# Queries of two heads per product, tokens stationary and weights moving, in a streaming encoder step with a PEER expert mixer

## The chip, the cores and the metric

One core of a Trainium2 chip runs the whole kernel. The metric is the device time of one execution in microseconds. The kernel before was run three times: 3314.46, 3316.83 and 3318.41 us, median 3316.83 us. One further execution was profiled.

## The reference, cut to what matters

The kernel computes one layer for 1024 prompt tokens and 32 sample tokens of width 1024: a first half (adaLN modulation, a combined input projection, a recurrent group and an mLSTM group, an output projection with a residual) and then the PEER mixer, which the change touches:

```python
def block_fn(xb):                       # 128 tokens
    q = (xb @ wq).reshape(128, 8, 256)  # 8 heads, a query of 256 each
    q = q * lax.rsqrt(jnp.mean(q * q, axis=-1, keepdims=True) + EPS)
    s1 = einsum('phd,kd->phk', q[..., :128], k1)   # 128 keys
    s2 = einsum('phd,kd->phk', q[..., 128:], k2)
    v1, i1 = lax.top_k(s1, 16); v2, i2 = lax.top_k(s2, 16)
    cand = (v1[..., :, None] + v2[..., None, :]).reshape(128, 8, 256)
    sv, si = lax.top_k(cand, 16)
    expert = take(i1, si // 16) * 128 + take(i2, si % 16)
    g = softmax(sv)
    act = gelu(einsum('phkd,pd->phk', u[expert], xb))
    return einsum('phk,phkd->pd', g * act, v[expert])
```

Each token so reads 128 rows of `u` and 128 rows of `v`, 4 KB each; everything is float32.

## The kernel before

**Stages.** Until about 550 us the kernel does the first half. Its last part goes over nine row tiles in the order `ORDER` (the sample tile first, then the eight prompt tiles): `turn_y(i)` transposes the gated heads, `project(i, c)` multiplies them with half c of `w_out` (L849; eight products, each 128 x 512), and on VectorE `projected(i, c)` evicts (L1661), `residual(i)` adds the input row (L1669) and `scaled(i)` makes the normalised `h2` (L1677 to L1680). ScalarE's `x1_norm` and `x1_root` (L1160, L1165) stand between the last two.

**PEER.** `tile(t, p, r, rn)` is written once for each engine and called for nine tiles. Inside, it goes over steps h (eight heads of a prompt tile; the 32 sample tokens, laid out for four heads at once, take two steps) and over 16 slots j. The unit of work is the slot: one of the 16 experts that each of 128 tokens chose in a head. There are 1056 slots. For each, GpSimd issues an indirect DMA (L605) that gathers 128 rows of 8 KB (`u` and `v` of an expert side by side, 1 MB) into a place of a ring; VectorE's `dot` (L1814) multiplies `u` with the token and sums; ScalarE's `weight` (L1248 to L1256) makes gelu times gate and a diagonal matrix in one of four buffers; TensorE's `mix` (L930) multiplies the diagonal with `v` into the accumulator, which frees the place (`v_free`). The ring has 8 places and takes in three more in the course of tiles 2, 4 and 6 (`joins`). GpSimd's wait for `v_free` ahead of each gather closes the loop.

**Query and route, two heads ahead.** Beside the slots of step h, the engines work out the experts of the head that `ahead` names, two steps on. TensorE's `query` (L901) comes before slot 0: for each half c, eight products with a 128 x 128 block of the weights as stationary operand and the 128 tokens (`h2T`) moving, so that the query stands with its 256 features on partitions; for head `S_AT` (5) sixteen products more (L908) give the query of the 32 sample tokens for head t. ScalarE's `query` behind slot 0 waits for them (`q_mm`) and makes a copy `qts` (L1215) and the squares `qsq` (L1220). TensorE's `scores` behind slot 2 multiplies `qts` with the keys (L920) and `qsq` with a column of ones (L922), which gives the sum of squares for each token. ScalarE's `norm` (L1233) takes the root. VectorE's `route` steps (L1727 to L1798) follow the dots of slots 6 to 15, one or two behind each, and end in `experts`, which writes the indices `gidx` and signals `idx_ready` to GpSimd. ScalarE's `softmax` (L1238) and VectorE's `gates` (L1804, L1805) make the gates.

**The beginning of PEER** is written out by hand on each engine. TensorE (from L940 on): `turn(0, 0)`, `project(7, 0)`, `turn(0, 1)`, `turn_y(8)`, `query(0, 0)`, the first half of `project(7, 1)`, `scores(0, 0)`, its second half, `project(8, 0)`, `project(8, 1)`, `query(0, 1)`, `scores(0, 1)`, `turn_sample()`, a wait until VectorE has evicted the last projection, and then tile 0. VectorE:

```python
scaled(NT - 3); projected(NT - 2, 0); route(0); projected(NT - 2, 1); residual(NT - 2)
projected(NT - 1, 0); scaled(NT - 2); gates(0, 0); projected(NT - 1, 1); residual(NT - 1)
# tile 0, head 0:  dot 0, dot 1, scaled(NT - 1), route(1), dot 2, ...
```

GpSimd stores the residual of tile i (`store_x1`, L534) up to i = 7, waits for `project(8, 0)` (the ring's first places lie where its weights were) and issues gathers 0 and 1 as soon as the first indices are there; gathers 2 and 3 wait for `project(8, 1)`; gather 4 stands behind `store_x1(8)` and so behind `residual(8)`; gather 7 waits for `h2_ready` of the last tile, which is `scaled(8)`; from gather 8 on each waits for a `mix`. SyncE loads the query weights (L435): heads 0 and 1 once the last numerators are out, heads 2 to 4 and the final norm's weights after the transposes of `turn_y(8)` (`y_tr`), head 5 after `project(7, 1)`, heads 6 and 7 and the modulation row after `scaled(8)`.

Of the kernel before, what the change touches and what calls it, by code (L numbers as in the profile page):

```python
# [13 lines left out]
P = 128  # L14
# [53 lines left out]
def build(nc, A, outs):  # L68
    with ExitStack() as ctx:
# [71 lines left out]
        wq_half = [r[:, 0:8192].rearrange("p (h k n) -> p h k n", h=4, k=KD) for r in (r_vo, r_hT)]  # L141
        wqs = [wq_half[h // 4][:, h % 4] for h in range(HEADS)]
# [21 lines left out]
        qrt, qrs, nsv0, psm, prs, fss, frs = (work(1) for _ in range(7))  # L164
# [69 lines left out]
        c_exp, c_silu = sem("c_exp"), sem("c_silu")  # L234
# [3 lines left out]
        vo_ld, wout_ld = [sem("v_ld"), sem("o_ld")], [sem(f"wout_ld{c}") for c in range(2)]  # L238
# [4 lines left out]
        lam_abs, lam_exp, c8_ready = sem("lam_abs"), sem("lam_exp"), sem("c8_ready")  # L243
# [22 lines left out]
        s_tr, s_ev = sem("s_tr"), sem("s_ev")  # L266
        route_step, gate_step, w_step, fin_step = sem("route_step"), sem("gate_step"), sem("w_step"), sem("fin_step")
# [23 lines left out]
        def number(t, h):  # L291

            return t * HEADS + h

# [65 lines left out]
        def _(sp):  # L360
# [69 lines left out]
            for c in range(2):  # L430
                sp.wait_ge(z_mm, VO + 16 + 2 * c)
                sp.dma_start(wout[:, c], A["w_out"][c].rearrange("p (k n) -> p k n", k=KD)).then_inc(wout_ld[c], 16)

            def load_wq(h):
                sp.dma_start(wqs[h], A["peer_wq"][h].rearrange("p (k n) -> p k n", k=KD)).then_inc(wq_ld[h], 16)  # L435
# [177 lines left out]
        def _(pe):  # L613
# [38 lines left out]
            pe.wait_ge(c_silu, 1)  # L652
# [174 lines left out]
            def project(i, c, ks=range(KD)):  # L827
                t = ORDER[i]
                r = rows(t)
                if i == 0:  # L830
                    pe.wait_ge(wout_ld[0], 16)
                    pe.wait_ge(wout_ld[1], 16)
# [59 lines left out]
            def query(t, h, p):  # L892

                m = number(t, h)
# [8 lines left out]
                if h == S_AT:  # L903
                    if t == 0:
                        pe.wait_ge(s_ev, 1)
                    for c in range(2):
                        for k in range(KD):
                            mm = nc.tensor.matmul(ps[:, 4, 2 * P + c * DEC:2 * P + (c + 1) * DEC],  # L908
                                                  wqs[t][:, k, c * P:(c + 1) * P], h2Ts[:, k, :],
                                                  start=k == 0, stop=k == KD - 1)  # L910
                mm.then_inc(q_mm, 1)

            def scores(t, h):

                m = number(t, h)
                pe.wait_ge(q_sb, m + 2)
                pe.wait_ge(r_cp, m + 1)
                for c in range(2):
                    q = qts[:, c, :] if t < NT - 1 else qs[c][:, h * P:(h + 1) * P]
                    nc.tensor.matmul(ps[:, 5, c * P:(c + 1) * P], q, kTt[:, c, :], start=True, stop=True)  # L920
                for c in range(2):
                    mm = nc.tensor.matmul(ps[:, 6, 0:1], qsq[:, c, :], ones[:, 0:1], start=c == 0, stop=c == 1)  # L922
# [26 lines left out]
            project(NT - 1, 1)  # L949
# [23 lines left out]
        def _(act):  # L973
# [290 lines left out]
            for j in range(2):  # L1264
                turned(0, j, 0, P)
# [719 lines left out]
```

## Time and profile before

| | us |
|---|---|
| median of 3 runs | 3316.83 |
| lowest, highest | 3314.46, 3318.41 |
| the profiled execution, its own time | 3311.17 |
| its span in the trace | 3309.4 |
| mean granted TensorE clock, share of full speed | 0.978 |

The span is what the trace covers, from the first instruction to the last; 1.8 us of the execution's own time lie around it. Busy time is given for each engine: PE is TensorE's products, PEld its weight loads, DVE VectorE, ACT ScalarE, POOL GpSimd, SP SyncE. A product in float32 shows as two records of the trace, a transpose as one, and records overlap: the time that one takes of TensorE is the distance from start to start.

### The profile page before, as it was taken

The page shows a single profiled execution, that of the slowest core. Times are in us where ns is not written, and L with a number is a line of the kernel's source. Part 1 is how long each engine was busy: PE and PEld are TensorE (multiplying, and loading weights), DVE is VectorE, ACT ScalarE, POOL GpSimd, SP SyncE. Part 2 cuts the span into 40 slices and gives each one's busy share as a digit, 9 for nine tenths or more (in the row PEclk, how much of TensorE's full clock was granted, in tenths as well). Part 3 has the DMA queues.
Part 4 walks back from the last instruction along what each step waited for, and adds up shares of the span by engine and source line. Part 5 has one row for each costly group of instructions (what it writes and reads, how often), then busy time and mean ns, then how long its engine had stood idle before and what let it go on. Part 6 is the DMA issues. An engine that isn't in the chain of part 4 may idle for free. (4 is left out here: it accounts for less than half of the span.)

```text
span 3309.4 us, 35627 instructions
## 1 busy us (share of the span) xinstructions
PE 2896.6 (88%) x9454; PEld 1414.1 (43%) x9454; DVE 2231.2 (67%) x5472; ACT 2156.4 (65%) x7216; POOL 1385.8 (42%) x1135
## 2 busy tenths in 40 slices
PE   7999999888888888888898888888888898889876
PEld 5665455444334443444344334343434344434321
DVE  5687265776676667666766676667666766676665
ACT  3332143677776777777777777777777777777775
POOL 0000110445544544545455544554454445544553
PEclk9999999999999999999999999999999999999999
DMA  7232133999999999999999999999999999999997
GB/s 284 86 105 74 30 121 124 371 419 419 419 416 402 419 419 417 409 420 420 419 403 420 420 419 416 420 420 414 401 420 421 419 410 420 420 418 394 421 420 307
DMA packets 170096, 1191.05 MB, mean 360 GB/s; under 512 B 20058, under 2 KB 21498, under 8 KB 30242
## 3 DMA queue, kind: packets, MB, share of 16 engines
q0 software_dynamic: 155808, 1118.53, 82.0%
q1 hardware_dynamic: 14084, 70.23, 5.7%
q8 instruction: 75, 1.23, 0.2%
q14 instruction: 129, 1.06, 0.1%
HBM read 1179.42 MB, written 9.25 MB: 359 GB/s over the span
## 5 line engine op out<-in xcount | busy, mean ns | idle before, releaser
L930 PE MATMUL ps<-r_w,r_yT 128*128 128x512 f32 (+1 forms) x2712 | 1323.7, 624 | 252.4 <-ACT r_yT L1256 250.4
L605 POOL DMA_INDIRECT r_w<-in_peer_uv,gidx x678 | 859.0, 1267 | 881.5 <-PE ps L930 843.0
L1814 DVE SCALAR_TENSOR_TENSOR r_yT<-r_w,r_qk 128x1024 bf16<-128x1024 f32 x678 | 830.6, 1226 | 499.2 <-DMA r_w<-in_peer_uv,gidx 495.8
L930 PEld LDWEIGHTS ps<-r_w,r_yT 128*128 128x128 f32 (+1 forms) x2712 | 487.9, 193 | 1014.1 <-ACT r_yT L1256 595.3
L1248 ACT ACTIVATE mixc<-mixc 128x1 f32<-128x1 f32 x1056 | 208.2, 197 | 465.9 <-DVE r_yT L1814 465.1
L930 PE MATMUL ps<-r_yT 128*128 128x512 f32 (+1 forms) x904 | 444.7, 622 | 71.7 <-ACT r_yT L1256 70.0
L1256 ACT ACTIVATE r_yT<-ident,mixc 128x128 f32<-128x128 f32 x1024 | 411.3, 402 | 33.3
L1252 ACT ACTIVATE mixc<-mixc 128x1 f32<-128x1 f32 x1056 | 408.9, 387 | 35.0
L1251 ACT ACTIVATE mixc<-mixc 128x1 f32<-128x1 f32 x1056 | 408.7, 387 | 33.8
L605 POOL DMA_INDIRECT r_yT<-in_peer_uv,gidx x226 | 293.2, 1297 | 273.3 <-PE ps L930 261.5
L1814 DVE SCALAR_TENSOR_TENSOR r_yT<-r_yT,r_qk 128x1024 bf16<-128x1024 f32 x226 | 276.8, 1226 | 173.7 <-DMA r_yT<-in_peer_uv,gidx 173.1
L930 PE MATMUL ps<-r_qk,r_yT 128*128 128x512 f32 (+1 forms) x608 | 301.4, 621 | 45.5 <-ACT r_yT L1256 44.6
L1250 ACT ACTIVATE mixc<-gate,mixc 128x1 f32<-128x1 f32 x1056 | 296.1, 280 | 0.0
L930 PEld LDWEIGHTS ps<-r_yT 128*128 128x128 f32 (+1 forms) x904 | 160.8, 192 | 315.9 <-ACT r_yT L1256 180.8
L605 POOL DMA_INDIRECT r_qk<-in_peer_uv,gidx x152 | 190.9, 1256 | 189.6 <-PE ps L930 169.7
L1814 DVE SCALAR_TENSOR_TENSOR r_yT<-r_qk 128x1024 bf16<-128x1024 f32 x152 | 186.4, 1226 | 111.5 <-DMA r_qk<-in_peer_uv,gidx 111.3
L702 PE MATMUL ps<-r_hT,r_w 128*128 128x384 f32 (+1 forms) x768 | 232.8, 465 | 2.1 <-DVE r_hT L1420 1.8
L930 PEld LDWEIGHTS ps<-r_qk,r_yT 128*128 128x128 f32 (+1 forms) x608 | 107.6, 191 | 222.5 <-ACT r_yT L1256 129.0
L1249 ACT ACTIVATE mixc<-mixc 128x1 f32<-128x1 f32 x1056 | 198.5, 188 | 0.0
L702 PEld LDWEIGHTS ps<-r_hT,r_w 128*128 128x128 f32 x768 | 147.1, 192 | 86.6 <-issue 6.2
L1215 ACT ACTIVATE r_yT<-ps 128x256 f32<-128x256 f32 x64 | 24.5, 383 | 157.7 <-PE ps L901 113.3
L901 PEld LDWEIGHTS ps<-r_wq,r_hT 128*128 128x128 f32 x1024 | 119.4, 192 | 15.2 <-issue 15.2
(293 smaller groups left out, 2791.9 us busy)
## 6 DMA issues: line engine op xcount, KB each, us to landing
r_w<-in_ada_w SPq DMA_DIRECT2D x18, 1024.0 KB, 5.3
r_w<-in_peer_uv,gidx POOLq DMA_INDIRECT x678, 17.1
r_w<-in_w_lin SPq DMA_DIRECT2D x16, 512.0 KB, 7.2
r_vo<-in_x_prompt SPq DMA_DIRECT2D x8, 512.0 KB, 6.5
r_qk<-in_ada_w SPq DMA_DIRECT2D x2, 2048.0 KB, 16.1
r_w<-in_w_out SPq DMA_DIRECT2D x2, 2048.0 KB, 8.3
r_w<-in_x_prompt SPq DMA_DIRECT2D x8, 512.0 KB, 3.4
x_dram<-r_w POOLq DMA_DIRECT2D x8, 512.0 KB, 3.6
```

The source lines that it names most:

```text
L605: pool.indirect_dma_start(ring[i], None, table, bass.IndirectOffsetOnAxis(gidx_t[:, h, j:j + 1], 0)).then_inc(e_ld[i], 16)
L702: m = nc.tensor.matmul(ps[:, bank, 0:n], wblk[:, nblk % 8, k, :], hT[:, k, c0:c0 + n], start=k == 0, stop=k == KD - 1)
L901: mm = nc.tensor.matmul(ps[:, 4, c * P:(c + 1) * P], wqs[h][:, k, c * P:(c + 1) * P], h2T[:, p, k, :], start=k == 0, stop=k == KD - 1)
L930: mm = nc.tensor.matmul(ps[0:r, 2 * p + c, :], diag[:, j % 4, 0:r], row[:, D + c * 512:D + (c + 1) * 512], start=h == 0 and j == 0, stop=h ...
L1215: nc.scalar.activation(qts[:, :, :], q, ACT.Copy)
L1248: nc.scalar.activation(sq[:, i:i + 1], d, ACT.Square, scale=(TANH_K * GELU_C) ** 0.5)
L1249: nc.scalar.activation(kd[:, i:i + 1], d, ACT.Copy, scale=TANH_K)
L1250: wch.link(nc.scalar.activation(gd[:, i:i + 1], gate_t[:, h, j:j + 1], ACT.Copy, scale=d))
L1251: wch.link(nc.scalar.activation(th[:, i:i + 1], sq[:, i:i + 1], ACT.Tanh, scale=d, bias=kd[:, i:i + 1]))
L1252: wch.link(nc.scalar.activation(wc[:, i:i + 1], th[:, i:i + 1], ACT.Identity, scale=gd[:, i:i + 1], bias=gd[:, i:i + 1]))
L1256: nc.scalar.activation(diag[:, j % 4, 0:r], (ident if r == P else sel32)[:, 0:r], ACT.Copy, scale=wc[:, i:i + 1]).then_inc(dg_ready, 1)
L1814: V.scalar_tensor_tensor(udump[j % 2], ring[i][:, 0:D], 1.0, h2[:, t, :], ALU.mult, ALU.mult, accum_out=dots[:, i:i + 1]).then_inc(dot_don ...
```

## The change

TensorE multiplies a pair of heads at once: eight products with 128 tokens stationary (`h2T`) and 512 weight columns moving, in two parts of four, part 0 ahead of slot 0 and part 1 behind it, at even heads only. The query then stands with tokens on partitions, and is brought back to features on partitions by two transposes (`turn_query`, behind slot 2) between two copies on ScalarE (`qsq` in `query`, now behind slot 3, and `qts` in `turned_query`, behind slot 5). The sum of squares comes from ScalarE's Square with `accum_out` in place of the two products with ones, except in the sample tile. `scores` moves behind slot 4, `norm` behind slot 7, and VectorE's route steps go one slot later, from slot 7 on, with the last four behind slot 15. The sample query becomes a part of its own behind slot 0 (`query_sample`). At the beginning, `turn_y(8)` goes behind the query, the query of head 1 comes with that of head 0, `scores(0, 1)` goes into the middle of `project(8, 1)`, and `route(1)` goes from behind dot 1 to ahead of `projected(8, 1)` and `residual(8)`. The weights of a pair lie interleaved by k and are loaded in halves of four k. Four semaphores become two, and two are new.

```diff
-            def query(t, h, p):
+            def query(t, h, p, part):
                 pe.wait_ge(h2_ev, t * 2 + 2)
-                pe.wait_ge(q_sb, m + 1)
+                pe.wait_ge(q_sb, number(t, h) + 1)
                 if t == 0:
-                    pe.wait_ge(wq_ld[h], 16)
+                    pe.wait_ge(wq_ld[h + part], 16)
-                for c in range(2):
-                    for k in range(KD):
-                        mm = nc.tensor.matmul(ps[:, 4, c * P:(c + 1) * P], wqs[h][:, k, c * P:(c + 1) * P], h2T[:, p, k, :],
-                                              start=k == 0, stop=k == KD - 1)
+                for k in range(4 * part, 4 * part + 4):
+                    mm = nc.tensor.matmul(ps[:, 4, :], h2T[:, p, k, :], wq_pair[h // 2][:, k, :], start=k == 0, stop=k == KD - 1)
+                if part:
+                    mm.then_inc(q_mm, 1)
...
+            def turn_query(t, h):
+                m = number(t, h)
+                pe.wait_ge(q_sb, m + 2)
+                if m:
+                    pe.wait_ge(qt_sb, m)
+                for c in range(2):
+                    mm = nc.tensor.transpose(ps[:, 6, c * P:(c + 1) * P], qsq[:, c, :], ident[:, :])
+                mm.then_inc(qt_tr, 1)
...
-                for c in range(2):
-                    mm = nc.tensor.matmul(ps[:, 6, 0:1], qsq[:, c, :], ones[:, 0:1], start=c == 0, stop=c == 1)
+                if t == NT - 1:
+                    for c in range(2):
+                        mm = nc.tensor.matmul(ps[:, 6, 0:1], qsq[:, c, :], ones[:, 0:1], start=c == 0, stop=c == 1)
...
+            pe.wait_ge(nd_done, NT)
+            query(0, 0, 0, 0)
+            query(0, 0, 0, 1)
             turn_y(NT - 1)
-            pe.wait_ge(nd_done, NT)
-            query(0, 0, 0)
+            pe.wait_ge(o_ev, 2 * (NT - 2) + 1)
+            turn_query(0, 0)
             pe.wait_ge(p_ready, NT)
             project(NT - 2, 1, range(4))
-            pe.wait_ge(o_ev, 2 * (NT - 2) + 1)
             scores(0, 0)
             project(NT - 2, 1, range(4, KD))
             project(NT - 1, 0)
-            project(NT - 1, 1)
-            query(0, 1, 0)
+            turn_query(0, 1)
+            project(NT - 1, 1, range(4))
             scores(0, 1)
+            project(NT - 1, 1, range(4, KD))
...
-                    if ra == P:
-                        query(ta, ha, p if ha >= 2 else 1 - p)
+                    if ra == P and ha % 2 == 0:
+                        query(ta, ha, p if ha >= 2 else 1 - p, 0)
...
                         mix(t, h, p, r, j)
-                        if ra and j == 2:
+                        if ra == P and ha % 2 == 0 and j == 0:
+                            query(ta, ha, p if ha >= 2 else 1 - p, 1)
+                        if ra == P and ha == S_AT and j == 0:
+                            query_sample(ta)
+                        if ra == P and j == 2:
+                            turn_query(ta, ha)
+                        if ra and j == 4:
                             scores(ta, ha)
...
-                act.wait_ge(q_mm, m + 1)
+                act.wait_ge(q_mm, products_of(t, h))
...
-                nc.scalar.activation(qts[:, :, :], q, ACT.Copy)
+                nc.scalar.activation(qts[:, :, :], q, ACT.Square, accum_out=qss)
...
-                nc.scalar.activation(qsq[:, :, :], q, ACT.Square).then_inc(q_sb, 1)
+                nc.scalar.activation(qsq[:, :, :], q, ACT.Copy).then_inc(q_sb, 1)
+
+            def turned_query(t, h):
+                m = number(t, h)
+                act.wait_ge(qt_tr, m + 1)
+                act.wait_ge(q_sb, m + 2)
+                nc.scalar.activation(qts[:, :, :], ps[:, 6, 0:256].rearrange("p (c t) -> p c t", c=2), ACT.Copy).then_inc(qt_sb, 1)
...
+            query(0, 0)
             turned_y(NT - 1)
-            query(0, 0)
+            turned_query(0, 0)
             norm(0)
-            softmax(0)
+            query(0, 1)
             x1_norm(NT - 2)
             x1_root(NT - 2)
+            softmax(0)
+            turned_query(0, 1)
+            norm(1)
             x1_norm(NT - 1)
             x1_root(NT - 1)
-            query(0, 1)
...
             scaled(NT - 2)
             gates(0, 0)
+            route(1)
             projected(NT - 1, 1)
             residual(NT - 1)
...
                     if t == 0 and h == 0:
                         scaled(NT - 1)
-                        route(1)
```

## Rows read from the trace of the kernel before

**Rows 1.** page, busy us (share of the span) xinstructions

```profile
PE 2896.6 (88%) x9454; PEld 1414.1 (43%) x9454; DVE 2231.2 (67%) x5472; ACT 2156.4 (65%) x7216; POOL 1385.8 (42%) x1135
```

**Rows 2.** DMA engines' share and GB/s, last two columns, in chosen stretches

```profile
588.75:609.30 20.55, 17.59 (x100) 12.11 (x98) 15.15 (x42) 11.41 (x26) 9.86 (x10) 1.00 0.97 367
...
1065.00:1070.00 5.00, 4.51 (x16) 2.25 (x16) 3.92 (x8) 4.73 (x20) 2.89 (x3) 1.00 0.71 251
...
1800.00:2100.00 300.00, 258.23 (x802) 122.66 (x801) 208.40 (x539) 222.82 (x769) 150.17 (x120) 0.99 1.01 418
```

**Rows 3.** waits in 600 to 3200 us: total us, times, longest

```profile
POOL r_w L605 <- PE ps L930: 820.5, 585, 8.9
...
DVE r_yT L1814 <- DMA r_w<-in_peer_uv,gidx: 473.1, 548, 2.7
```

**Rows 4.** timeline of TensorE, start of PEER: start, us, records merged

```profile
567.43 0.60 PE L824 MATMUL ps<-ident,r_vo 128*128 128x128 f32 x4
568.33 3.81 PE L901 MATMUL ps<-r_wq,r_vo 128*128 128x128 f32 x32 [0.30 <-issue]
571.98 3.60 PE L849 MATMUL ps<-r_w,r_yT 128*128 128x512 f32 x8
575.41 0.61 PE L920 MATMUL ps<-kTt,r_yT 128*128 128x128 f32 x4
575.86 0.51 PE L922 MATMUL ps<-ones,r_yT 128*128 128x1 f32 x4
```

**Rows 5.** timeline of ScalarE, start of PEER

```profile
572.18 0.38 ACT L1215 ACTIVATE r_yT<-ps 128x256 f32<-128x256 f32 x1 [3.46 <-PE ps L901]
572.46 0.38 ACT L1220 ACTIVATE r_yT<-ps 128x256 f32<-128x256 f32 x1
...
587.20 1.06 ACT L1160 ACTIVATE r_qk<-r_w 128x1024 f32<-128x1024 f32 x1 [4.24 <-DVE r_w L1669]
...
588.37 1.28 ACT L1165 ACT_TABLE_LOAD   x1
```

**Rows 6.** timeline of VectorE, start of PEER

```profile
576.40 0.30 DVE L1727 MAX8 r_yT<-ps 128x8 f32<-128x128 f32 x1 [5.95 <-PE ps L922]
...
585.13 0.17 DVE L1798 SCALAR_TENSOR_TENSOR gidx<-r_yT 128x16 int32<-128x16 f32 x1
...
594.47 1.23 DVE L1669 TENSOR_TENSOR r_w<-r_w,r_qk 128x1024 f32<-128x1024 f32 x1
...
601.16 0.29 DVE L1727 MAX8 r_yT<-ps 128x8 f32<-128x128 f32 x1
...
612.50 0.17 DVE L1798 SCALAR_TENSOR_TENSOR gidx<-r_yT 128x16 int32<-128x16 f32 x1
```

**Rows 7.** timeline of GpSimd, start of PEER

```profile
588.33 1.03 POOL L605 DMA_INDIRECT r_w<-in_peer_uv,gidx  x1 [0.32 <-issue]
...
594.41 0.94 POOL L605 DMA_INDIRECT r_yT<-in_peer_uv,gidx  x1 [3.78 <-PE ps L849]
...
598.53 0.96 POOL L605 DMA_INDIRECT r_w<-in_peer_uv,gidx  x1 [0.30 <-issue]
...
607.08 0.93 POOL L605 DMA_INDIRECT r_w<-in_peer_uv,gidx  x1 [5.03 <-DMA x_dram<-r_w]
```

**Rows 8.** timelines around a step with the sample query (tile 1, step 3)

```profile
1059.23 3.66 PE L908 MATMUL ps<-r_hT,r_vo 128*128 128x32 f32 x32
...
1064.96 0.94 POOL L605 DMA_INDIRECT r_w<-in_peer_uv,gidx  x1 [7.18 <-PE ps L930]
...
1060.74 1.23 DVE L1814 SCALAR_TENSOR_TENSOR r_yT<-r_yT,r_qk 128x1024 bf16<-128x1024 f32 x1 [1.27 <-DMA r_yT<-in_peer_uv,gidx]
...
1073.34 1.23 DVE L1814 SCALAR_TENSOR_TENSOR r_yT<-r_w,r_qk 128x1024 bf16<-128x1024 f32 x1 [0.21 <-DMA r_w<-in_peer_uv,gidx]
```

**Rows 9.** page, queues that bring instructions

```profile
q8 instruction: 75, 1.23, 0.2%
q14 instruction: 129, 1.06, 0.1%
```

More of the change, by code:

```diff
@@ L139, in build @@
         h2 = r_qk[:, :].rearrange("p (t d) -> p t d", t=NT)
-        wq_half = [r[:, 0:8192].rearrange("p (h k n) -> p h k n", h=4, k=KD) for r in (r_vo, r_hT)]
-        wqs = [wq_half[h // 4][:, h % 4] for h in range(HEADS)]
+        wq_half = [r[:, 0:8192].rearrange("p (g k n) -> p g k n", g=2, k=KD) for r in (r_vo, r_hT)]
+        wq_pair = [wq_half[g // 2][:, g % 2] for g in range(HEADS // 2)]
+        wqs = [wq_pair[h // 2][:, :, (h % 2) * DQ:(h % 2 + 1) * DQ] for h in range(HEADS)]
         ring = [r_w[:, 4096 + i * 2048:6144 + i * 2048] for i in range(2)] + [r_yT[:, i * 2048:(i + 1) * 2048] for i in range(2)] + [
@@ L163, in build @@
         sv, si, pexp = work(16), work(16).bitcast(U32), work(16)
-        qrt, qrs, nsv0, psm, prs, fss, frs = (work(1) for _ in range(7))
+        qrt, qrs, nsv0, psm, prs, fss, frs, qss = (work(1) for _ in range(8))
         dots = mixc[:, 0:PLACES]
@@ L237, in build @@
         w_ld = [sem(f"w_ld{i}") for i in range(8)]
-        vo_ld, wout_ld = [sem("v_ld"), sem("o_ld")], [sem(f"wout_ld{c}") for c in range(2)]
+        vo_ld, wout_ld = [sem("v_ld"), sem("o_ld")], sem("wout_ld")
         n2_ld = [sem(f"n2_ld{i}") for i in range(2)]
@@ L911, in query @@
-                mm.then_inc(q_mm, 1)
+                        mm = nc.tensor.matmul(ps[:, 6, 2 * P + c * DEC:2 * P + (c + 1) * DEC], wqs[t][:, k, c * P:(c + 1) * P],
+                                              h2Ts[:, k, :], start=k == 0, stop=k == KD - 1)
+                mm.then_inc(q_mm, 1)
+            def turn_query(t, h):
[6 more added lines that the diff above has]
+                mm.then_inc(qt_tr, 1)
@@ L913, in scores @@
             def scores(t, h):
                 m = number(t, h)
-                pe.wait_ge(q_sb, m + 2)
                 pe.wait_ge(r_cp, m + 1)
+                if t < NT - 1:
+                    pe.wait_ge(qt_sb, m + 1)
+                else:
+                    pe.wait_ge(q_sb, m + 2)
                 for c in range(2):
                     q = qts[:, c, :] if t < NT - 1 else qs[c][:, h * P:(h + 1) * P]
-                    nc.tensor.matmul(ps[:, 5, c * P:(c + 1) * P], q, kTt[:, c, :], start=True, stop=True)
@@ L921, in scores @@
[L921 to L922 removed]
+                    mm = nc.tensor.matmul(ps[:, 5, c * P:(c + 1) * P], q, kTt[:, c, :], start=True, stop=True)
+                if t == NT - 1:
+                    for c in range(2):
+                        mm = nc.tensor.matmul(ps[:, 6, 0:1], qsq[:, c, :], ones[:, 0:1], start=c == 0, stop=c == 1)
                 mm.then_inc(r_mm, 1)
@@ L1280, in tile @@
                         weight(t, h, r, j)
-                        if ra == P and j == 0:
+                        if ra == P and j == 3:
                             query(ta, ha)
+                        if ra == P and j == 5:
+                            turned_query(ta, ha)
                         if ra == DEC and j == 0:
@@ L1285, in tile @@
                         if t == 0 and h == 0 and j == 1:
-                            norm(1)
                             turned_sample()
@@ L1289, in tile @@
                             softmax(number(t, h) + 1)
-                        if ra and j == 6:
+                        if ra and j == 7:
                             norm(number(ta, ha))
@@ L1899, in tile @@
                     dot(t, h, 6)
+                    dot(t, h, 7)
                     if ra:
                         best_scores(n + 2)
-                    dot(t, h, 7)
+                    dot(t, h, 8)
                     if ra:
                         best_places()
-                    dot(t, h, 8)
+                    dot(t, h, 9)
                     if ra:
                         next_scores()
-                    dot(t, h, 9)
+                    dot(t, h, 10)
                     if ra:
                         next_places()
-                    dot(t, h, 10)
+                    dot(t, h, 11)
                     if ra:
                         best_sums(n + 2)
-                    dot(t, h, 11)
-                    if ra:
-                        sum_places()
                     dot(t, h, 12)
```

54 lines of the change are left out of this document (30 added, 24 removed).

## The prediction

> **What bounds the kernel now.** I read the page's busy times first. TensorE has the largest share, 88% [rows 1], so one would look for the gain there. The stretches say otherwise: in the steady part the DMA engines are at 1.01 of their time and move 418 GB/s while TensorE is busy for 258 us of 300 [rows 2]. The waits close the case: VectorE's dots wait for gathers (548 times for the r_w places alone), while GpSimd's gathers wait for `mix`, 820.5 us in all [rows 3]; that wait is the ring being full, which is what a DMA queue that always has work looks like. The pace of landings is the metronome: the dots of tile 1 that waited for data at 1060.74 and 1073.34 are five slots apart [rows 8], 2.52 us for 1.05 MB. So from about 590 us to the end the time is bytes over 418 GB/s, and only two things can move it: when the stream of gathers starts without a hole after it, and whether the ring ever runs dry for good.
>
> **The change in the steady part.** Old query: 32 records from 568.33 to the next work at 571.98, 3.65 us per head [rows 4]. New: a product with 512 columns costs what `project`'s do, four in 571.98 to 575.41, 3.43 us [rows 4]; eight for a pair, 6.87 us, so 3.43 us per head. The products with ones go: between L922 at 575.86 and what follows it about 0.36 us. Two transposes come: four cost 0.60 us or less [rows 4], so about 0.25. TensorE saves 0.22 + 0.36 - 0.25 = 0.33 us per head, 21 us over the 64 heads of the prompt tiles. It lies under the DMA: credited with 0. ScalarE gets one copy of 0.38 us per head [rows 5] and a read of the sum, by its like some 0.2 us, 0.6 us in a head of 16 x 2.5 = 40 us, in which it is idle for a quarter: 0. The moved route steps end three slots' worth of work later at most, and their indices are wanted 8 to 11 slots ahead of the head's mixes, thus not before slot 5 of the next step, 12 us later: 0. Tables: ScalarE's functions per head are the same.
>
> New waits. `turn_query` waits for ScalarE's copy behind weight 3; queued behind it are `mix` 3 and, through `v_free`, a gather. Count from dot 0 with 2.5 us a slot: weight and diagonal put mix k at 3.0 + 2.5k if TensorE is free. At an even step part 0 ends at 5.6, mix 0 (1.72 us) at 7.3, part 1 at 10.8, so mix 1 starts 5.3 us late; mix 2 is through at 14.2, when weight 3 (10.5) and the copies (11.7) are long done; scores at 17.9 find `turned_query` done at 15.9. By mix 5 the lag is under 3 us, and it shrinks by 0.8 us a slot. What lag can the ring bear? The step with the sample query shows it: 3.65 + 3.66 us of products in one piece ahead of mix 0 held GpSimd for 7.18 us, a gather 6.4 us late by its 2.5 us rhythm, at a time when the ring had 8 places, and yet five slots landed in 12.60 us [rows 8]. 5.3 is under that: 0, with the other end, a loss of 0.5 us at each of the 31 pairs behind the first, kept as a rival.
>
> Queue q8 brings 1.23 MB and q14 1.06 MB of instructions [rows 9] for 35,627 instructions, about 64 bytes each. TensorE loses 3072 query records and loads, 512 of the products with ones, gains 256: 3328 fewer, 0.21 MB. Spread over 16 engines that is 0.5 us less; ScalarE gets some six instructions and waits per head, 0.02 MB more. I take +0.3 us for both, since landings and not the mean decide, and keep -8 us (0.21 MB on one engine of 16, at 26 GB/s) as a bound.
>
> The new weight layout still loads 8 KB runs per partition in eight 1 MB loads: 0. The merged semaphores have the same last event: 0.
>
> **The start, where the time is.** All in us of the trace before, work traced forward.
>
> 1. The pair's query starts at 568.33 as before and takes 6.87: 575.2. `turn_y(8)`, 0.45, now follows: 575.65. That holds `y_tr` and SyncE's loads for heads 2 to 4 back by 7.7 us; they and the norm's weights are 3.5 MB, done by 587, wanted at 606: covered.
> 2. ScalarE: Square, read, Copy from 575.4, 0.95: 576.35. Transposes: 576.6. Half of `project(7, 1)`: 580.05. Scores: 0.6 to the end, where there were 0.99 with the ones. `best_scores` starts at 580.65 against 576.40 [rows 6]: **4.25 late**.
> 3. `route(0)` takes 8.9 (576.40 to 585.30 [rows 6]): 589.55. `projected` and `residual(7)`: 591.5. `project(8, 0)` ends at 580.5 + 3.43 + 6.87 = 590.8, in time. First gather: 588.33 + 4.25 [rows 7] = **592.6**.
> 4. ScalarE: `x1_norm(7)`, 1.27, and root to 593.0; then the table for Exp, 1.28 [rows 5], `softmax(0)` and `turned_query(0, 1)`: 595.3. TensorE has been waiting since 594.6, so scores(0, 1) end at 595.9 and `project(8, 1)` at 599.3: gathers 2 and 3 come at **599.6**, not 594.41 [rows 7].
> 5. VectorE: `scaled(7)` and `gates(0, 0)` to 596.2, then **`route(1)`**, 8.9 us: 605.1. (It took 11.5 from 601.16 to 612.67 [rows 6], with a wait for `norm` in the middle; `norm(1)` now comes first. The two are the bounds; 8.9 by the route next to it.)
> 6. Queued behind it: `projected(8, 1)`, 0.7, and `residual(8)`, 1.23: 607.1, where before it was 595.70 [rows 6]. GpSimd's store and gather 4 stand behind that: **608.3 against 598.53** [rows 7]. TensorE too waits for `projected(8, 1)` ahead of tile 0.
> 7. Dots 0 and 1, `scaled(8)`: 612.2. Gather 7 at 612.5 (607.08 [rows 7]); the last query loads likewise. Mix 0 ends near 613.3, mix 1 near 618.5, perhaps 3 us later at half clock, as TensorE idles for 6 us. The queue then holds 18 us of work from gather 4 on: no new hole.
>
> The balance: from 588.75 to 609.30 the kernel before moved 20.55 x 367 = 7.54 MB [rows 2]. By the time gather 4 starts moving, 609.3, the new one has moved two stores (0.65 MB) and four gathers (4.19 MB). 2.70 MB are missing: 6.4 us at 418 GB/s. In the old stretch 20.55 x 51 / 418 = 2.5 us were lost to two starts with few gathers in flight; there is one such start more, +1.3. Lower bound: if the hole between gathers 3 and 4 were half filled, 4; upper: gather 4's whole delay with the slower route, 9.8 + 2.6 = 12.4.
>
> **Sum:** 0 (TensorE) + 0.3 + 6.4 + 1.3 = **+8.0 us**. Against the profiled execution's own 3311.17 that is 3319.2; its own time lies 5.7 below the median of the runs, so I put the 8.0 on the median: 3324.8 us. About 0.2% of the time, 6.6 us, is what a measurement can tell from no change.
>
> **The rivals.**
> - *The sample step's stalls are real, and vanish* (faster). At the sample step of tile 1 the DMA share falls to 0.71 and 251 GB/s in 1065 to 1070 [rows 2]: 5 x (418 - 251) / 418 = 2.0 us of capacity, 16 us if all eight are alike, and the new code breaks up that burst. 3324.8 - 16 = 3309. Against it: the landings did not miss a beat [rows 8]; the engines that idle are those ahead of the slowest. The Trainium skill (DMA: Bandwidth & Descriptors, "Why a DMA increments its semaphore by 16 and not by 1") says that a transfer counts as landed only once every engine that carries it has finished, which is how a mean share can fall with no landing late. Chance 7%.
> - *TensorE is the bound* (faster). It is the engine with the largest share [rows 1]; its 21 us would be gained, less the start: 3324.8 - 21 = 3304. Against it: its queue empties between mixes, since it is busy for 258 of 300 us [rows 2]. The Trainium skill (Perfetto Trace Analysis, "Identifying the Most-Contended Engine") would have the most occupied engine improved first; by occupancy alone that is TensorE, and the sum would be -13 us, not +8. Chance 3%.
> - *The instructions count on the slowest DMA engine*: -8 offsets the start: 3317. Nothing in the rows says which engine carries q8. Chance 12%.
> - *The start costs less than worked out*, through a wait that is shorter than traced or loads that fill the hole: +2 to +6, 3321. Chance 20%.
> - *The even steps drain the ring* (slower). Place: mix 1 of each even step, where 3.43 + 1.72 + 3.43 us stand in a row. It decides once the lag passes what the ring bears, above 6.4 us by rows 8, and VectorE's own backlog at step 0 of a tile could add to it. Price 0.5 us at 31 pairs: 3340. Chance 8%.
>
> The forecast itself has 50%, spread over 3322 to 3330.
>
> **Chances.** Slower by over 0.2% (above 3323.5): most of the forecast, 0.42, part of the smaller start, 0.04, and the drained ring, 0.08, so 0.54. Within: 0.37. Faster: 0.09. The range takes in the upper bound of the start and half the drained ring, and below it the instruction rival: 3312 to 3336.
>
> **What would show it.** Right: gathers 0, 2, 4 at about 592.6, 599.6, 608.3; a hole in the DMA share between 605 and 609; `route(1)` ahead of the first dot; the landings' 2.5 us unchanged; dips of the sample steps gone with no gain. Wrong: gather 4 before 603, or five slots that land in more than 13 us at even steps, or in less than before across a tile.

## The result, and the profile after

The changed kernel takes 3322.93 us in the median of 14 runs (3320.60 to 3325.15), the kernel before 3315.16 in 14 (3311.48 to 3318.41). The ratio is 1.0023, 95% interval 1.0015 to 1.0030: 7.8 us slower, where +8.0 was forecast. (The forecast's 3324.8 us starts from the median of the first three runs, 3316.83; 1.7 of its 1.9 us too much come from there.) The profiled execution of the changed kernel took 3322.97 us, with a span of 3321.2 and a mean TensorE clock of 0.964. Taken a second time (`e12_change_again`, below), the ratio was 1.0027.

The page, engines' busy time and the two queues that bring instructions:

```profile
PE 2884.2 (87%) x7790; PEld 1283.3 (39%) x7790; DVE 2223.1 (67%) x5472; ACT 2190.7 (66%) x7342; POOL 1397.0 (42%) x1135
...
q8 instruction: 62, 1.02, 0.1%
q14 instruction: 131, 1.07, 0.1%
```

TensorE has 1664 products less than in [rows 1], q8 13 packets and 0.21 MB less than in [rows 9], as worked out; q14 has two packets more. None of that came back as time.

The DMA engines, last two columns share and GB/s, in stretches of the same kernel:

```profile
590.60:611.15 20.55, 14.16 (x41) 6.46 (x40) 18.89 (x56) 7.35 (x16) 6.34 (x7) 0.83 0.67 249
...
608.00:611.00 3.00, 3.00 (x5) 1.22 (x5) 3.00 (x6) 2.14 (x7) 1.37 (x2) 0.58 0.58 242
611.00:614.00 3.00, 2.44 (x6) 0.88 (x6) 2.93 (x6) 2.89 (x8) 2.39 (x3) 1.00 0.73 231
1075.00:1080.00 5.00, 5.00 (x15) 2.31 (x14) 2.59 (x5) 3.58 (x13) 2.53 (x3) 1.00 1.01 419
1800.00:2100.00 300.00, 260.62 (x610) 111.75 (x611) 206.06 (x529) 223.58 (x780) 150.36 (x117) 0.95 1.00 413
```

The steady part is as it was, 413 GB/s at a share of 1.00 beside 418 [rows 2]. The sample products of tile 1 start at 1069.99 here, 10.8 us later than in [rows 8], and the dip that stood behind them is gone in this execution (1.01 in 1075 to 1080, beside 0.71 in 1065 to 1070 before [rows 2]), with nothing gained. What is new is the first row. All that stands ahead of PEER comes 1.85 us later in this execution (the store of residual 6 is issued at 561.25, before at 559.40); in other executions of kernels with the same first half it comes at 557.72 to 562.08, so this is not the change's. The first row is therefore the old stretch 588.75 to 609.30 moved by 1.85: 249 GB/s beside 367, which is 2.4 MB less or 5.8 us at 418 GB/s. Behind it stand 242 and 231 where the queue ran at 418.

The start of PEER on TensorE (start, us, records merged, what ended the idle time):

```profile
570.17 7.10 PE L905 MATMUL ps<-r_vo,r_wq 128*128 128x512 f32 x16 [0.73 <-issue]
577.12 0.60 PE L831 MATMUL ps<-ident,r_vo 128*128 128x128 f32 x4
578.21 0.41 PE L927 MATMUL ps<-ident,r_yT 128*128 128x128 f32 x2 [0.49 <-ACT r_yT L1253]
...
581.89 0.61 PE L940 MATMUL ps<-kTt,r_yT 128*128 128x128 f32 x4
...
607.57 5.13 PE L905 MATMUL ps<-r_vo,r_wq 128*128 128x512 f32 x8 [5.82 <-DVE r_qk L1706]
```

Sixteen records of 512 columns take 6.95 us (570.17 to 577.12); the transposes wait for ScalarE's copy; `scores(0, 0)` stands behind half a projection. At 607.57 part 0 of the next query begins after 5.82 us of waiting for VectorE. TensorE had idled, and the granted clock of 608 to 611 is 0.58 (the column ahead of the DMA share): most of it is at the lower of the two levels, 1.2 GHz. The eight records take 5.13 us, beside 3.60 for eight such records [rows 4].

The same stretch on VectorE (both routes, first and last instruction):

```profile
582.54 0.30 DVE L1772 MAX8 r_yT<-ps 128x8 f32<-128x128 f32 x1 [10.25 <-PE ps L940]
...
591.26 0.17 DVE L1843 SCALAR_TENSOR_TENSOR gidx<-r_yT 128x16 int32<-128x16 f32 x1
...
597.96 0.30 DVE L1772 MAX8 r_yT<-ps 128x8 f32<-128x128 f32 x1
...
606.74 0.17 DVE L1843 SCALAR_TENSOR_TENSOR gidx<-r_yT 128x16 int32<-128x16 f32 x1
```

And on GpSimd, gathers 0, 2, 4 and 7 and the store of residual 8:

```profile
594.47 1.03 POOL L612 DMA_INDIRECT r_w<-in_peer_uv,gidx  x1 [0.32 <-issue]
...
601.92 0.94 POOL L612 DMA_INDIRECT r_yT<-in_peer_uv,gidx  x1 [4.76 <-PE ps L855]
...
609.33 0.58 POOL L541 DMA_DIRECT2D x_dram<-r_w  x1 [5.23 <-DVE r_w L1714]
610.21 1.68 POOL L612 DMA_INDIRECT r_w<-in_peer_uv,gidx  x1 [0.31 <-issue]
...
614.84 1.98 POOL L612 DMA_INDIRECT r_w<-in_peer_uv,gidx  x1 [0.30 <-issue]
```

Take 1.85 off each and set them beside the steps of the prediction: `best_scores` at 580.69 (580.65 forecast), the indices of head 0 at 589.58 (589.55), gather 0 at 592.62 (592.6), gather 2 at 600.07 (599.6), `route(1)` from 596.11 to 605.06 (596.2 to 605.1), `residual(8)` through at 606.9 (607.1; 607.55 and 1.23 on VectorE, L1714), gather 4 at 608.36 (608.3), gather 7 at 612.99 (612.5). The chain reads backwards from GpSimd's row 609.33: it idled 5.23 us for VectorE's `residual` (L1714), which stands behind `route(1)`, which stands behind scores that came late because two heads' products went first.

How much of it is lost for good is seen once the ring is full again, at the dot of slot 18, which waits for its data in both kernels. VectorE's timeline before:

```profile
650.88 1.23 DVE L1814 SCALAR_TENSOR_TENSOR r_yT<-r_yT,r_qk 128x1024 bf16<-128x1024 f32 x1 [1.27 <-DMA r_yT<-in_peer_uv,gidx]
```

And after:

```profile
660.35 1.23 DVE L1859 SCALAR_TENSOR_TENSOR r_yT<-r_yT,r_qk 128x1024 bf16<-128x1024 f32 x1 [0.99 <-DMA r_yT<-in_peer_uv,gidx]
```

9.47 us later, less the 1.85: 7.6. The prediction had 7.7 for the start. One such landing is good to about 2 us: in two other executions with the kernel before's own start (`e8` and `e10`, below) slot 18 lands 0.2 earlier and 1.8 later, and in `e4`, with the changed kernel's start, at +9.4.

### The profile page after: what moved, and what is told of

Its sections match the earlier page's. It is cut to its first block and busy times, and to the rows that moved or that the text cites. A ratio compares the mean times of both kernels' runs of the same rounds, so it can differ in the third digit from the quotient of the medians.

```text
span 3321.2 us, 32616 instructions
## 1 busy us (share of the span) xinstructions
PE 2884.2 (87%) x7790; PEld 1283.3 (39%) x7790; DVE 2223.1 (67%) x5472; ACT 2190.7 (66%) x7342; POOL 1397.0 (42%) x1135
## 3 DMA queue, kind: packets, MB, share of 16 engines
q14 instruction: 131, 1.07, 0.1%
## 5 line engine op out<-in xcount | busy, mean ns | idle before, releaser
L612 POOL DMA_INDIRECT r_w<-in_peer_uv,gidx x678 | 887.6, 1309 | 888.1 <-PE ps L951 860.0
L951 PEld LDWEIGHTS ps<-r_w,r_yT 128*128 128x128 f32 (+1 forms) x2712 | 498.1, 195 | 993.5 <-ACT r_yT L1297 534.4
L1297 ACT ACTIVATE r_yT<-ident,mixc 128x128 f32<-128x128 f32 x1024 | 411.4, 402 | 33.3
L612 POOL DMA_INDIRECT r_yT<-in_peer_uv,gidx x226 | 275.5, 1219 | 249.7 <-PE ps L951 233.8
L905 PE MATMUL ps<-r_vo,r_wq 128*128 128x512 f32 x256 | 116.5, 599 | 6.6 <-DVE r_qk L1706 5.8
L905 PE MATMUL ps<-r_hT,r_wq 128*128 128x512 f32 x256 | 115.1, 592 | 0.0
```

The lines of the kernel that those rows point to most:

```text
L612: pool.indirect_dma_start(ring[i], None, table, bass.IndirectOffsetOnAxis(gidx_t[:, h, j:j + 1], 0)).then_inc(e_ld[i], 16)
L905: mm = nc.tensor.matmul(ps[:, 4, :], h2T[:, p, k, :], wq_pair[h // 2][:, k, :], start=k == 0, stop=k == KD - 1)
L951: mm = nc.tensor.matmul(ps[0:r, 2 * p + c, :], diag[:, j % 4, 0:r], row[:, D + c * 512:D + (c + 1) * 512], start=h == 0 and j == 0, stop=h ...
L1297: nc.scalar.activation(diag[:, j % 4, 0:r], (ident if r == P else sel32)[:, 0:r], ACT.Copy, scale=wc[:, i:i + 1]).then_inc(dg_ready, 1)
```

## The experiments

A landing below is the dot of slot 18, less the shift of that execution's first half; ratios are to the kernel before in runs on the same chip.

**The change once more.**

> The changed kernel once more, on the chip of the two others, as the measure of how well ratios of two calls can be compared: 1.0023 within 0.001.

1.0027 (1.0017 to 1.0037), median 3322.00, as expected. Slot 18 at 658.84 with the first half 0.47 later: +7.5. From 588 to 633 us its DMA engines moved 321 GB/s (share and GB/s in the last two columns):

```profile
588.00:633.00 45.00, 34.85 (x88) 15.17 (x87) 30.51 (x77) 22.06 (x68) 19.06 (x17) 0.89 0.84 321
```

The kernel before in the same stretch:

```profile
588.00:633.00 45.00, 35.68 (x142) 20.80 (x140) 32.70 (x92) 29.07 (x85) 18.46 (x19) 0.89 0.98 390
```

45 x 69 = 3.1 MB, which is 7.4 us at 418 GB/s. From slot 18 to slot 1040 it fell behind by 0.4 us more, in the first execution by 2.2. The steady part of the kernel before itself differs by as much from execution to execution (`e8` 1.8 behind, `e10` 0.9 ahead), so between nothing and 2 us is all that can be said of it from here. The dip of the sample step, gone in the first execution, is back in this one:

```profile
1075.00:1080.00 5.00, 5.00 (x13) 2.25 (x12) 2.48 (x5) 3.82 (x14) 2.55 (x2) 0.86 0.66 231
```

**The old order at the start, with the new steady part.** Heads 0 and 1 get queries of one head each, 256 columns moving, at the old places:

```diff
+            turn_y(NT - 1)
             pe.wait_ge(nd_done, NT)
-            query(0, 0, 0, 0)
-            query(0, 0, 0, 1)
-            turn_y(NT - 1)
+            query_one(0)
...
+            project(NT - 1, 1)
+            query_one(1)
             turn_query(0, 1)
-            project(NT - 1, 1, range(4))
             scores(0, 1)
-            project(NT - 1, 1, range(4, KD))
...
-            route(1)
             projected(NT - 1, 1)
...
                         scaled(NT - 1)
+                        route(1)
```

> The changed kernel in the steady part, but its beginning in the old order on all engines, with the queries of heads 0 and 1 multiplied one head at a time (256 weight columns moving). Theory of the start: the first gather within 1 us of its place before, gather 4 too; what is left is the steady part's own cost, 0 to 2 us, ratio 1.0000 to 1.0008. Theory of the steady part: 1.0020 or more stays.

Gathers 0, 2 and 4 in GpSimd's timeline:

```profile
588.00 1.03 POOL L612 DMA_INDIRECT r_w<-in_peer_uv,gidx  x1 [0.33 <-issue]
...
593.97 0.94 POOL L612 DMA_INDIRECT r_yT<-in_peer_uv,gidx  x1 [3.67 <-PE ps L855]
...
598.09 1.38 POOL L612 DMA_INDIRECT r_w<-in_peer_uv,gidx  x1 [0.30 <-issue]
```

0.9999 (0.9990 to 1.0008), median 3313.26 beside 3312.95. Gathers 0, 2 and 4 are back where they were (588.33, 594.41, 598.53 [rows 7]) and the loss is gone; the interval leaves at most 2.7 us of it. So the start costs what was measured, and products that move the weights, transposes, Square with a sum and the later route steps together cost no more than that rest. (The profiled execution took 3315.23, 2.0 over this median, and slot 18 lands at +2.3 in it.)

The new steady part has one wait of its own, though. At the sample step of tile 0 the granted clock is at its lower level here, the sample products take 6.87 us (before 3.66 at such a step [rows 8]), `scores`, now behind slot 4, come late, and VectorE stands at `best_scores` ahead of dot 8. TensorE, the DMA engines (740 to 750) and VectorE:

```profile
735.02 6.87 PE L916 MATMUL ps<-r_hT,r_vo 128*128 128x32 f32 x32
...
740.00:745.00 5.00, 5.00 (x13) 3.20 (x14) 3.17 (x6) 2.94 (x15) 0.00 (x0) 0.50 0.87 359
745.00:750.00 5.00, 5.00 (x11) 2.13 (x10) 1.23 (x2) 2.52 (x9) 2.60 (x2) 0.75 0.43 125
...
752.37 0.30 DVE L1782 MAX8 r_yT<-ps 128x8 f32<-128x128 f32 x1 [5.77 <-PE ps L940]
```

Slots 54 to 62 take 3.3 us more than eight times 2.49; in the kernel before it is 0.3. The changed kernel has such waits too, 16.5 us in 640 to 3200 us (22.7 in its second execution), where the kernel before has 4.9:

```profile
DVE r_yT L1772 <- PE ps L940: 16.5, 7, 5.8
...
DVE r_yT L1727 <- PE ps L922: 4.9, 8, 0.9
```

Its tile 0 was spared in both executions, and in the later tiles most is caught up: no sample step of the two executions loses more than 1.5 us, where runs with the old steady part lose up to 1.2.

**`route(1)` back behind dot 1, all else as changed.**

```diff
             gates(0, 0)
-            route(1)
             projected(NT - 1, 1)
...
                         scaled(NT - 1)
+                        route(1)
```

> The changed kernel with route(1) put back behind dot 1 of tile 0. Theory of the start (the loss is the hole in the stream of gathers): projected(8, 1) and residual(8) no longer stand behind route(1), so gather 4 comes at about 604 us instead of 610 and follows gather 3 without a hole; 3.5 us of idle transfers and one restart of 1.3 us come back, so 4 to 5 us, ratio to the kernel before near 1.0009. Theory that the loss is in the steady part (even steps drain the ring, or instruction traffic): nothing changes, 1.0023.

Gathers 2, 4 and 7 in GpSimd's timeline:

```profile
601.35 0.94 POOL L612 DMA_INDIRECT r_yT<-in_peer_uv,gidx  x1 [4.76 <-PE ps L855]
...
605.47 1.32 POOL L612 DMA_INDIRECT r_w<-in_peer_uv,gidx  x1 [0.30 <-issue]
...
613.47 0.94 POOL L612 DMA_INDIRECT r_w<-in_peer_uv,gidx  x1 [4.04 <-DMA x_dram<-r_w]
```

Gather 4 comes 4.2 us earlier (605.47 less this first half's 1.28 is 604.19, beside 608.36), but the ratio is 1.0019 (1.0010 to 1.0028): 1.3 to 2.7 us back by the middle values, with intervals that overlap the changed kernel's, and not 4 to 5. The landing says 2.2, the bytes of 588 to 633 (344 GB/s, 1.0 MB more than the second profiled execution) 2.5. What the expectation left out: gathers 0 to 3 stay where the pair's query put them, and gather 7 comes hardly earlier (612.2 without the shift, beside 613.0), after 4.04 us idle, so only part of the hole closes. The sample step of tile 0 takes another 1.3 us in this execution. Put back with all else as changed, `route(1)` is the smaller share of the loss.

**The moved route in the kernel before.** `query(0, 1)` ahead of `project(8, 1)`, its scores in the middle, `norm(1)` and `route(1)` early:

```diff
             project(NT - 1, 0)
-            project(NT - 1, 1)
             query(0, 1, 0)
+            project(NT - 1, 1, range(4))
             scores(0, 1)
+            project(NT - 1, 1, range(4, KD))
...
             gates(0, 0)
+            route(1)
             projected(NT - 1, 1)
...
                         scaled(NT - 1)
-                        route(1)
```

> The kernel before with one part of the change alone: route(1) ahead of projected(8, 1), and for that query(0, 1) ahead of project(8, 1) and scores(0, 1) in its middle. Theory of the start: gather 4 comes about 8 us later than before (near 607 against 598.5), a hole in the transfers, +5 to +7 us, ratio 1.0015 to 1.0021, with no other edit in it. Theory of the steady part: 1.0000.

The same three gathers, 0, 2 and 4:

```profile
589.41 1.03 POOL L605 DMA_INDIRECT r_w<-in_peer_uv,gidx  x1 [0.33 <-issue]
...
599.96 0.94 POOL L605 DMA_INDIRECT r_yT<-in_peer_uv,gidx  x1 [8.25 <-PE ps L849]
...
608.01 1.68 POOL L605 DMA_INDIRECT r_w<-in_peer_uv,gidx  x1 [0.30 <-issue]
```

1.0020 (1.0011 to 1.0029), 6.7 us. Less the 1.08 of this first half, gather 0 is in time (588.33), gather 2 is 4.5 late, gather 4 8.4; the landing is +7.3. So either half of the rearrangement costs most of the loss by the landings: 5.4 us with the pair's query, 7.3 with the early route, 7.6 with both. Given the 2 us by which a landing is uncertain, the three can't be ranked, but they don't add: 5.4 and 7.3 would be 12.7. I read it so: both hold back gathers of the same few microseconds, one that is late for two reasons is late once, and what counts is the bytes missing when the gap has closed. That reading fits the three landings; no run tests it by itself.

**Is TensorE the bound?** Sixteen spare products behind slot 8 of 62 steps:

```diff
+                        if ra == P and j == 8:
+                            for _ in range(16):
+                                nc.tensor.matmul(ps[:, 6, 384:512], ident[:, :], kTt[:, 0, :], start=True, stop=True)
```

> The changed kernel with 16 spare products of 128 columns on TensorE behind slot 8 of each of 62 steps, about 3.65 us each, 226 us in all; their result is not used. If the transfers bound the steady part: no change against the changed kernel, ratio 1.0023 within 0.001. If TensorE is the bound: all of it shows, ratio near 1.07.

The page's TensorE and q8:

```profile
PE 3013.0 (91%) x9774; PEld 1515.1 (46%) x9774; DVE 2221.1 (67%) x5472; ACT 2187.6 (66%) x7342; POOL 1318.5 (40%) x1135
...
q8 instruction: 77, 1.26, 0.2%
```

One burst in TensorE's timeline (tile 1), and the `mix` behind it:

```profile
1048.49 3.73 PE L996 MATMUL ps<-kTt,ident 128*128 128x128 f32 x32
1052.06 1.88 PE L951 MATMUL ps<-r_w,r_yT 128*128 128x512 f32 x4
```

Each burst is 3.57 us (1048.49 to 1052.06), 221 us in 62 steps, ten times what the change saves, and q8 has 15 packets more than in the changed kernel. (The page's busy time grows by 129 only, as the mixes' records are shorter, at a mean clock of 0.976 for 0.964.) The ratio is 1.0026 (1.0016 to 1.0037), the change's own. Neither TensorE's total time nor its instructions bound the steady part; the bursts stand where TensorE had time, and where they do not is tried below (`e9`, `e6`).

**Do the dips of the sample steps cost?** In the kernel before, 14 of the 16 products of the sample tile's query are left out at each of eight steps, so the sample tile's queries are not the reference's:

```diff
-                        for k in range(KD):
+                        for k in range(1):
```

> The kernel before with 14 of the 16 products of the sample query left out at each of the eight sample steps (the sample tile's queries are not those of the reference), so that TensorE's burst is 4.1 us and not 7.3. If the dips of the transfer rate at those steps cost time: they go, and 16 us with them, ratio 0.995. If only engines ahead of the slowest idle there: the dips go and the time stays, 1.000.

The stretch of [rows 2] (share and GB/s in the last two columns):

```profile
1065.00:1070.00 5.00, 5.00 (x18) 2.61 (x18) 2.89 (x7) 4.43 (x16) 2.81 (x3) 1.00 1.01 398
```

The dip is filled, 1.01 and 398 GB/s beside 0.71 and 251 [rows 2], and the ratio is 1.0005 (0.9996 to 1.0014). The 16 us that the mean share seemed to offer were never there.

**How much lag does the ring bear?** Spare products of 256 columns right behind part 0 at even steps (the expectation says ahead of it), and so ahead of mix 0, eight (`e9`) or sixteen (`e6`):

```diff
                         query(ta, ha, p if ha >= 2 else 1 - p, 0)
+                        for _ in range(8):
+                            nc.tensor.matmul(ps[:, 5, 256:512], ident[:, :], kTt[:, :, :].rearrange("p c n -> p (c n)"),
+                                             start=True, stop=True)
```

> The changed kernel with eight spare products of 256 columns ahead of part 0 of the query at even steps only (3.4 us; result not used), so that mix 1 stands about 8.7 us behind its place instead of 5.3. If the ring of 8 places bears some 10 us: no change, 1.0023. If it bears only what was seen, 6.4 us: 2 us lost at each even step of tiles 0 and 1, +10 us or more, ratio 1.005.

> The same with sixteen spare products (6.9 us): mix 1 about 12 us late. If a ring of 8 places bears 10 us and one of 11 bears 17: a loss of 2 to 3 us at each of the 8 to 12 even steps while the ring has 8 or 9 places, +20 to +30 us on the changed kernel, ratio 1.009 to 1.011, and none in the tiles with 11 places. TensorE as the bound: +214 us. No loss at all: the ring bears more than worked out.

The changed kernel at such a step (TensorE, tile 1): part 0 and mix 1:

```profile
1025.00 3.60 PE L905 MATMUL ps<-r_hT,r_wq 128*128 128x512 f32 x8
...
1033.58 1.88 PE L951 MATMUL ps<-r_w,r_yT 128*128 128x512 f32 x4
```

The same step with eight spare products behind part 0:

```profile
1032.09 3.60 PE L905 MATMUL ps<-r_hT,r_wq 128*128 128x512 f32 x8
1035.52 3.62 PE L985 MATMUL ps<-kTt,ident 128*128 128x256 f32 x16
...
1044.12 1.88 PE L951 MATMUL ps<-r_w,r_yT 128*128 128x512 f32 x4
```

In the changed kernel mix 1 starts at 1033.58; its diagonal was there at 1028.9 (ScalarE's L1297 at 1028.47, and the 0.45 that other mixes start behind theirs), so it is 4.7 us late, for 5.3 forecast. In `e9` it is 3.45 later again. Ratios: 1.0050 (1.0035 to 1.0065) with eight, 1.0170 (1.0154 to 1.0185) with sixteen. The first two tiles of `e9`, share and GB/s in the last two columns:

```profile
600.00:920.00 320.00, 282.98 (x692) 128.44 (x690) 213.57 (x559) 224.00 (x784) 145.78 (x123) 0.94 0.99 402
920.00:1260.00 340.00, 300.61 (x748) 133.79 (x748) 233.16 (x610) 253.82 (x880) 161.21 (x132) 0.97 1.01 413
```

And `e6`, in tiles 0 and 1:

```profile
600.00:920.00 320.00, 279.16 (x743) 129.79 (x741) 210.32 (x554) 218.81 (x764) 147.58 (x120) 0.98 0.97 392
920.00:1260.00 340.00, 301.09 (x785) 139.07 (x784) 221.64 (x580) 238.59 (x829) 154.53 (x127) 0.98 0.97 393
```

The expectations had 1.005 for eight if only 6.4 us are borne, and 1.009 to 1.011 for sixteen, which was too low. Against the changed kernel's 412 and 414 GB/s in the same two stretches, `e9` lacks 3.2 MB in the first tile and nothing in the second; its landings fall 6.4 us behind by tile 1, step 1, and stay there. Of these 6.4 us 3.8 come at one place, slots 56 to 58, the sample step of tile 0 at the lower clock that `e2` shows above, and not at an even step. That leaves some 2.6 us for the even steps of tile 0. `e6` falls 29 us behind in tiles 0 and 1, with 8 places, and 14 more by the start of tile 4, as places join, and 2 after that: with 10 or 11 places a lag of some 12 us (4.7 + 2 x 3.45) costs next to nothing. So the rival's mechanism exists. The ring of 8 bears the changed kernel's lag at the even steps (`e2`), and 7 us more cost 29. Why `e9` loses in tile 0 and nothing in tile 1, with as many places, is so explained in part (its tile 1 had no such sample step); the rest is open.

**Do ScalarE's instructions count?** Twenty-four spare copies of one column per step, in slots in which ScalarE has time:

```diff
+                        if ra and 8 <= j < 14:
+                            for n in range(4):
+                                nc.scalar.activation(rstd1[:, n:n + 1], epsc, ACT.Copy)
```

> The changed kernel with 24 spare one-column copies on ScalarE in slots 8 to 13 of each of 62 steps: 1488 instructions, about 0.1 MB or 12 more packets of 8 KB on q14. ScalarE has some 10 us of idle time in a step and they take about 3. If the landings pay for ScalarE's instruction packets one by one (0.7 us each, as single landings in the trace are late every 17 slots or so): +7 to +8 us on the changed kernel, ratio near 1.0046. If instruction traffic spreads over the engines: 1.0023 to 1.0025.

Its page:

```profile
q14 instruction: 143, 1.17, 0.1%
```

The dots (VectorE's timeline):

```profile
1253.55 1.23 DVE L1862 SCALAR_TENSOR_TENSOR r_yT<-r_yT,r_qk 128x1024 bf16<-128x1024 f32 x1 [0.43 <-DMA r_yT<-in_peer_uv,gidx]
...
1256.70 1.22 DVE L1862 SCALAR_TENSOR_TENSOR r_yT<-r_w,r_qk 128x1024 bf16<-128x1024 f32 x1 [1.44 <-DMA r_w<-in_peer_uv,gidx]
```

1.0055 (1.0041 to 1.0068), above the 1.0046 expected, with 143 packets of q14: some 10 us over the changed kernel's ratio, for 12 packets more. Its landings fall behind evenly, from 1.5 us ahead of the changed kernel's first execution at slot 18 to 7.0 behind at slot 1040 (8.5 us; beside the second execution 10.3). The rows show how: landings are 2.49 apart, and here and there one is 0.66 late (1253.55 to 1256.70, 3.15), about every 14 slots, where in the kernel before it is every 17. Over 1024 slots that is some 73 late landings for 60, 13 more, which goes with 12 packets.

The run adds to ScalarE's time as well, but the times of q14's packets in the trace speak for the packets. Take the landings of slots 20 to 1040 that are 0.45 to 1.6 us late, the change of tile left out. In `e5` all 70 of them come within 5 us behind the start of a packet of q14, in the kernel before 49 of 50, in the changed kernel 46 of 47, where chance would give 10 to 16; of q8's packets that holds for 6, 4 and 4, which is chance.

**Fewer of them.** In the kernel before, one of ScalarE's six operations per slot goes: its constant is folded into the dot, the square and the gate.

```diff
-                nc.scalar.activation(sq[:, i:i + 1], d, ACT.Square, scale=(TANH_K * GELU_C) ** 0.5)
-                nc.scalar.activation(kd[:, i:i + 1], d, ACT.Copy, scale=TANH_K)
+                nc.scalar.activation(sq[:, i:i + 1], d, ACT.Square, scale=GELU_C ** 0.5 / TANH_K)
```

> The kernel before with one of ScalarE's six instructions per slot taken away: the dots come out already multiplied by the constant of the tanh argument (VectorE's product has a scalar operand that was 1.0), so the one-column copy kd goes, and the gate and the square take up the constant. 1056 instructions fewer, 8 packets of q14. If each packet costs the landings 0.7 us: -5 to -6 us, ratio 0.9983. If what the spare ScalarE instructions cost was their time and not their packets: ScalarE is idle a third of the time, so 0.9998 or more.

Its page:

```profile
q14 instruction: 121, 0.99, 0.1%
```

Eight packets and 1056 instructions less, and 1.0003 (0.9994 to 1.0012): my expectation of a gain was wrong. The late landings every 17 slots are gone, but others, by about 0.97 us every 22 or 23 slots, stand in their place. They too follow packets of q14 (38 of 39). The queue carries two main series: one every 43 us in the kernel before, 35 in `e5`, 49 here, which is ScalarE's, and one every 58 us in all three, which is not; the late landings here follow the second (packets at 1179.4 and 1239.3, late at 1183.1 and 1241.4). The pattern is no work of the fold alone, as `e1` and `e4` show it with ScalarE's instructions unchanged. Whose the second series is, and why one series or the other delays, is open; more of ScalarE's packets cost, fewer gain nothing.

**Both.** The old start, the new steady part and the folded constant:

> The changed kernel's steady part with the old order at the start, and the same constant folded. Both theories together (the loss was the start's, and ScalarE's packets cost 0.7 us each): the start costs 0, six more instructions per head cost 1 to 2 us, the fold gives back 5 to 6: ratio 0.9984 to 0.9990.

1.0000 (0.9991 to 1.0009), median 3313.20, where 0.9984 to 0.9990 was expected: the fold gives nothing back here either. No version of these beats the kernel before.

## Why the prediction was right, point by point

- *The bound.* Bytes over about 418 GB/s: `e4` (221 us of TensorE's time for nothing) and `e2` (its saving for nothing) bear it out. The Trainium skill (Perfetto Trace Analysis, "Identifying the Most-Contended Engine") has the engine with the highest occupancy optimised first, with HBM utilization in its place for DMA, and for TensorE MFU and the busy share of weight loads as the measure of headroom. TensorE's occupancy of 87 to 88% decided nothing here, and the -13 by occupancy alone is refuted.
- *The steady part at 0.* Shown by `e2`, to within its interval of 2.7 us. The lag of mix 1 was forecast at 5.3 and read at 4.7. That 6.4 us would be borne was read from one step of tile 1; `e9` shows that some 8 us are not quite borne in tile 0. What the prediction put at 0 without looking at it is VectorE's wait for `scores` at the sample step: the moved route was weighed by when its indices are wanted, not by the dot that stands behind its first step. The wait is 16.5 and 22.7 us in sum, up to 5.8 at once; in tile 4 of the changed kernel five slots (567 to 572) take 14.8 us, over the 13 that the prediction had set as a sign of trouble at even steps. Nearly all was caught up, but in tile 0 of `e2` it cost 3 us. That it stayed so cheap is luck.
- *The instructions at +0.3.* Not resolved: the two executions of the changed kernel give 2.2 and 0.4 behind slot 18. At 0.7 us a packet (`e5`) ScalarE's two more would be 1.4, within that spread. The bound of -8 for TensorE's packets is refuted from the other side, as 15 more cost nothing (`e4`).
- *The start, 7.7.* Measured 7.6 and 7.5 by the landings, 7.4 by the bytes. The times of steps 1 to 7 each hold within 0.5 us; the one that is off by that is gather 2 (step 4), and gather 7 behind it. The two terms of the sum were each a little off and made up for one another: the stretch itself lacked 5.8 us for 6.4 (5.12 MB moved, where 4.84 were forecast), and what follows it cost 1.8 for 1.3. In step 7 the half clock came, but at 1.5 us (5.13 for 3.60) and not 3; mix 0 ends at 613.4 and mix 1 at 618.6, where they were expected without it.
- *The rivals.* Stalls of the sample step: refuted (`e8`). That goes with the rule quoted in the prediction from the Trainium skill (DMA: Bandwidth & Descriptors), that a transfer has landed only when every engine that carries it is through. TensorE as bound: refuted. Drained ring: not at this lag. A smaller start: not so.
- What the sum didn't say, and `e1` and `e3` did, is that its start can't be split into a price for each edit.

## What to carry to other kernels

Where a kernel is one long stream of transfers, an edit is worth what it does to the moment when the stream starts and to the bytes that are missing when it has closed up; saved engine time under it is worth nothing, and delays that open the same gap don't add. Before merging two small pieces of work into a large one at the head of such a stream, ask which first transfer waits for the first piece alone. Test a suspected bound by adding to it: spare work that costs nothing settles it in one run, for the place where it stands.

## What the runs showed of the hardware

- ScalarE's instruction stream seems not to be free under a full DMA queue: 1536 more instructions were 12 more packets of q14 and 8.5 to 10.3 us by the landings, 0.7 to 0.9 us for each packet of 8.2 KB (1.07 MB / 131); TensorE's, 15 packets of 16.4 KB (1.26 MB / 77), cost nothing. The Trainium skill (Runtime: NRT & Kernel Launch, "Instruction fetch mechanics") has the sequencer refill its instructions in blocks of 16 KiB by a DMA queue of its own and calls the cost mostly hidden: q8 agrees with the size and the cost, q14 with neither, and part of q14's packets keep their pace when ScalarE's instructions change.
- A mean DMA share of 0.71 over 5 us cost nothing (`e8`), while a share of 0.97 over the first tiles of `e6` did: only the landings tell the two apart.
- A ring of 8 places of 1 MB bore a lag of 4.7 us at every second step; one of 8 cost some 2.6 us in its first tile and nothing in the second, one of 12 cost 29 us in two tiles; 10 places bore 12.
- The granted clock is not the same in two executions of one program: in 1065 to 1070 of the changed kernel it was 1.00 in the first and 0.66 in the second. The 32 records of the sample products in tile 0 took 6.87 us in `e2`, with the clock at 0.50, and 3.65 in the changed kernel.
